# Routing of a top-4 mixture of experts: order of choice, gather and last mixer product

## What was changed

The choice of four is marked by `match_replace` and a comparison instead of indices, a comparison with them, and a sum. Ranks count from 1, so that one subtraction falls away. `half_logits`, `turn_z` and `gather_first` now handle one half at a time, and are placed inside P7 and P4; the choice of tile 0 moves ahead of P4 on VectorE. Three products with zeros stand behind the first gather. The two PSUM banks of the first gather change places, and the blocks of `xg` are signalled one by one.

```diff
-            pool.iota(slot_no[:, :, :], pattern=[[0, 2], [1, CAP]], base=0, channel_multiplier=0,
+            pool.iota(slot_no[:, :, :], pattern=[[0, 2], [1, CAP]], base=1, channel_multiplier=0,
...
             for k in range(KD // 2):
-                ins = act.activation(xg[:, k, :, :], turn_ps[:, k * P:(k + 1) * P].rearrange("p (i j) -> p i j", i=2),
-                                     ACT.Identity, bias=cols[:, 41 + k:42 + k], scale=cols[:, 33 + k:34 + k])
-            ins.then_inc(xg_low, 1)
+                act.activation(xg[:, k, :, :], down_ps[:, k * P:(k + 1) * P].rearrange("p (i j) -> p i j", i=2),
+                               ACT.Identity, bias=cols[:, 41 + k:42 + k], scale=cols[:, 33 + k:34 + k]).then_inc(xg_low, 1)
             act.wait_ge(top_shift, 1)
-            act.activation(tex[:, :, :], tex[:, :, :], ACT.Exp).then_inc(top_exp, 1)
+            act.activation(gate1[:, :, :], gate1[:, :, :], ACT.Exp).then_inc(top_exp, 1)
...
+            def turn_z(t, i):
+
+                g = i if t == 0 else 1 - i
+                pe.wait_ge(z_ready, 2 * t + i + 1)
+                if t > 0:
+                    pe.wait_ge(z_taken, g + 1)
+                for k in range(4):
+                    kk = 4 * g + k
+                    mm = pe.transpose(wide[:, g, k * P:(k + 1) * P], xs[:, t, kk * P:(kk + 1) * P], ident[:, :])
+                mm.then_inc(z_turned, 1)
...
+            def gather_first(t, part):
+
+                ps = (down_ps, turn_ps)[part]
+                for k in range(4 * part, 4 * part + 4):
+                    mm = pe.matmul(ps[:, (k % 4) * P:(k % 4 + 1) * P], xs[:, t, k * P:(k + 1) * P], pick[:, t, :, :],
+                                   start=False, stop=(t == NT - 1), skip_group_check=True)
+                if t == NT - 1:
+                    mm.then_inc(gathered, 1)
+
+            def half_logits(t, g):
+
+                pe.wait_ge(z_taken, 2 * t + g + 1)
+                for i in range(4 * g, 4 * g + 4):
                     k = (i + 4 * t) % KD
...
-            product(bank_d, sum_of("wo", 3), w["T3"], 4, True).then_inc(product_done, 1)
+            product(bank_d, sum_of("wo", 3), w["T3"], 4, True, range(0, 2))
+            turn_z(0, 0)
+            turn_z(0, 1)
+            product(bank_d, sum_of("wo", 3), w["T3"], 4, True, range(2, 4)).then_inc(product_done, 1)
+            half_logits(0, 0)
+            half_logits(0, 1)
             pe.wait_ge(t_ready[3], no + 1)
             pe.wait_ge(y_d, 1)
             product(bank_d, A(1, 1), w["T4"], 4, False, range(0, 2))
-            turn_z(0)
-            product(bank_d, A(1, 1), w["T4"], 4, False, range(2, 3))
-            logits(0)
-            product(bank_d, A(1, 1), w["T4"], 4, False, range(3, 4)).then_inc(product_done, 1)
...
-            turn_z(1)
-            logits(1)
             pe.wait_ge(chosen_ready, 1)
             pe.matmul(rank0_ps, before[:, :], chosen[:, 0, :], start=True, stop=True).then_inc(rank0_done, 1)
+            product(bank_d, A(1, 1), w["T4"], 4, False, range(2, 3))
+            turn_z(1, 0)
+            product(bank_d, A(1, 1), w["T4"], 4, False, range(3, 4)).then_inc(product_done, 1)
+
             pe.wait_ge(bias_split, 1)
-            pe.wait_ge(z_ready, 4)
-            for ps in (down_ps, turn_ps):
-                clear(ps[:, :], True)
-
+            clear(down_ps)
+            half_logits(1, 0)
+            turn_z(1, 1)
+            clear(turn_ps)
             pe.wait_ge(pick_first, 1)
             pe.wait_ge(unit_normed, 2)
...
-            gather_first(0, range(KD))
+            gather_first(0, 0)
+            half_logits(1, 1)
+            gather_first(0, 1)
+            keep_busy(gate_ps, 3)
...
+            open_gate_up(0, 0)
             pe.wait_ge(pick_ready, 1)
             pe.wait_ge(unit_normed, 2 * NT)
-            gather_first(1, range(KD))
+            gather_first(1, 0)
+            gather_first(1, 1)
...
-                    if e == 0 and k == KD // 2:
-                        pe.wait_ge(xg_high, 1)
+                    if e == 0:
+                        pe.wait_ge(xg_low if k < KD // 2 else xg_high, k % (KD // 2) + 1)
...
-                if es[0] == 0:
-                    open_gate_up(0, es[0])
-                    pe.wait_ge(xg_low, 1)
-                else:
+                if es[0] != 0:
                     pe.wait_ge(xg_ready, 2 * q)
...
                 then(dve.max(top[:, t, :], logit[:, t, :]))
-                then(dve.max_index(topi[:, t, :], top[:, t, :], logit[:, t, :]))
-                then(dve.tensor_copy(topf[:, t, :], topi[:, t, 0:TOPK]))
-                then(dve.tensor_tensor(hit[:, t, :, :], expert_no.unsqueeze(1).to_broadcast([P, TOPK, NE]),
-                                       topf[:, t, :].unsqueeze(2).to_broadcast([P, TOPK, NE]), ALU.is_equal))
-                then(dve.tensor_reduce(rank1[:, t, :], hit[:, t, :, :].rearrange("p s e -> p e s"), AX.X, ALU.add))
-                dve.tensor_copy(chosen[:, t, :], rank1[:, t, :]).then_inc(chosen_ready, 1)
+                then(dve.memset(top[:, t, TOPK:], BIG))
+                then(dve.match_replace(out=rest[:, t, :], in_to_replace=top[:, t, :], in_values=logit[:, t, :],
+                                       imm_value=BIG))
+                dve.tensor_tensor(chosen[:, t, :], rest[:, t, :], logit[:, t, :],
+                                  ALU.not_equal).then_inc(chosen_ready, 1)
+
+            def pick_first_pair(t):
+                return dve.tensor_tensor(pick[:, t, :, :], slot_no[:, :, :],
+                                         rank_n[:, t, 0:2].unsqueeze(2).to_broadcast([P, 2, CAP]), ALU.is_equal)
...
-                then(dve.scalar_tensor_tensor(out=rank1[:, t, :], in0=ranks, scalar=1.0, in1=rank1[:, t, :],
+                then(dve.scalar_tensor_tensor(out=rank_n[:, t, 0:NE], in0=ranks, scalar=1.0, in1=chosen[:, t, :],
                                               op0=ALU.add, op1=ALU.mult))
-                then(dve.tensor_scalar(rank_n[:, t, 0:NE], rank1[:, t, :], 1.0, None, ALU.subtract))
...
             moments(0, 1, xs[:, 0, halves[1]])
+            norm_scale(0)
             after("wo", "P7")
             grow(1, 1, bank_d)
             dve.sem_inc(y_d, 1)
             dve.sem_inc(z_ready, 1)
-            norm_scale(0)
             moments(1, 1, xs[:, 1, halves[1]])
+            choose(0)
+            dve.wait_ge(rank0_done, 1)
+            place(0, rank0_ps)
+            pick_first_pair(0).then_inc(pick_first, 1)
             after("wo", "P4")
             grow(1, 0, bank_d, z_ready)
             moments(1, 0, xs[:, 1, halves[0]])
-            choose(0)
             norm_scale(1)
-            dve.wait_ge(rank0_done, 1)
-            place(0, rank0_ps)
-            pick_tile(0, 0).then_inc(pick_first, 1)
             choose(1)
             dve.wait_ge(rank1_done, 1)
             place(1, rank1_ps[:, 0:NE])
-            pick_tile(0, 1).then_inc(pick_ready, 1)
+            pick_first_pair(1).then_inc(pick_ready, 1)
```

More of the change, by code:

```diff
@@ L53 @@
 NEG = -1e30
+BIG = 3e38
 SW_ALPHA = 1.702
@@ L179, in build_layer @@
         top = sb("top", [P, NT, 8])
-        topi = sb("topi", [P, NT, 8], U32)
-        topf = sb("topf", [P, NT, TOPK])
-        tex = sb("tex", [P, NT, TOPK])
+        rest = sb("rest", [P, NT, NE])
         tsum = sb("tsum", [P, NT])
@@ L185, in build_layer @@
         gate1 = sb("gate1", [P, NT, NE])
-        rank1 = sb("rank1", [P, NT, NE])
         rank_n = sb("rank_n", [P, NT, ROUNDS * NE + 2])
@@ L234, in build_layer @@
         alpha_id = wrt[:, 0:4, :].rearrange("p k e -> p (k e)")
-        hit, hitg = [a.rearrange("p (t s e) -> p t s e", t=NT, s=TOPK)
-                     for a in (work[:, 0:256], work[:, 256:512])]
         wide = ctx.enter_context(nc.psum_tensor("wide", [P, 4, 512], F32))
@@ L948, in _ @@
             seven("oa", take_merged)
[L950 to L959, removed]
@@ L961, in logits, with clear @@
-            def logits(t):
-                for i in range(KD):
+            def turn_z(t, i):
[7 more added lines that the diff above has]
+                mm.then_inc(z_turned, 1)
+            def clear(ps):
+                pe.matmul(ps[:, :], zeros[:, :], bias3[:, 0:512], start=True, stop=False, skip_group_check=True)
@@ L964, in logits @@
                     k = (i + 4 * t) % KD
-                    if i % 4 == 0:
-                        pe.wait_ge(z_taken, 2 * t + i // 4 + 1)
                     mm = pe.matmul(logit_ps[t], feat[:, k, t * P:(t + 1) * P], wg[:, k, :],
-                                   start=(i == 0), stop=(i == KD - 1))
-                mm.then_inc(logits_ready, 1)
+                                   start=(i == 0), stop=(i == KD - 1), skip_group_check=True)
+                if g == 1:
+                    mm.then_inc(logits_ready, 1)
@@ new lines, in select, with gate_up_bias @@
+            def select(i, e):
+                return one_e[:, i, :] if e is None else sel3[:, e:e + 1].to_broadcast([3 * NE, CAP])
```

(49 more changed lines are left out.)

## The program it belongs to

```python
x = layer_norm(alpha * x + mixer(x))          # x: 256 tokens x 1024
logits = x @ w_router + b_router              # 32 experts
top_v, top_e = lax.top_k(logits, 4)
gates = softmax(top_v)
# each expert e, for its tokens:
gu = xb @ w_gu[e] + b_gu[e]
act = (clip(gu[:, 1024:], -7, 7) + 1) * silu_1702(min(gu[:, :1024], 7))
y = act @ w_down[e] + b_down[e]
x = layer_norm(alpha * x + sum of gate * y)
```

## Where the time went without the edit

| | |
|---|---|
| median of 3 runs | 1118.11 us |
| profiled execution: its time / span | 1115.32 us / 1113.6 us |
| PE, DVE, ACT busy | 1057.9, 316.4, 101.7 us |
| moved by DMA | 437.84 MB, mean 393 GB/s |
| P3 and P7 done, next loads issued by SyncE | 177.17 and 180.60 us |
| loads issued after P4 | 187.94, 188.31, 188.79 us |
| tile 0: choice on VectorE | 189.59 to 191.52 us |
| tile 1: choice on VectorE | 193.18 to 195.10 us |
| granted PE clock, 190 to 195 and 195 to 200 us | 0.81 and 0.85 |

### Its profile

The page is one execution under the profiler, slowest core; times in us unless marked ns, Lnnn a source line. Parts: engine busy times, 40 slices in busy tenths (PEclk is TensorE's granted clock), DMA queues, the critical chain, the costliest instruction groups (busy, mean ns, idle before and its releaser), DMA issues.

```text
span 1113.6 us, 11106 instructions
## 1 busy us (share of the span) xinstructions
PE 1057.9 (95%) x4894; PEld 506.9 (46%) x4894; DVE 316.4 (28%) x546; ACT 101.7 (9%) x167; POOL 25.3 (2%) x22
## 2 busy tenths in 40 slices
PE   9989998999999999998989999989899989999996
PEld 7845445454545454544444434343433324343442
DVE  1698887512122121212121211212121202021214
ACT  0021112110101010101010101000101001010101
POOL 3500000000000000000000000000000000000000
PEclk9999999999999999999999999999999999999998
DMA  9943796799999999999999999999999999999993
GB/s 298 412 162 141 283 416 252 307 428 427 428 431 431 431 431 430 430 429 433 428 429 431 433 429 433 428 431 431 432 430 431 426 431 431 431 430 434 427 416 134
DMA packets 28787, 437.84 MB, mean 393 GB/s; under 512 B 3616, under 2 KB 4192, under 8 KB 6624
## 3 DMA queue, kind: packets, MB, share of 16 engines
q1 hardware_dynamic: 28336, 436.86, 93.0%
q10 hardware_dynamic: 400, 0.23, 0.1%
HBM read 435.80 MB, written 1.05 MB: 392 GB/s over the span
## 4 chain that ended last, share of the span: by engine, by line
PE 53%; DMA 41%; DVE 4%; SPq 1%; issue 0%; ACT 0%; DVEq 0%
DMA arena<-in_w_gu_dram 39%; PE bank L1093 22%; PE bank L858 10%; PE bank L1136 9%; PE wide L1060 5%; DMA br_row<-in_b_router_dram 2%; PE bank L1052 2%; PE bank L1076 1%; PE bank L1104 1%; DVE gate_n L1390 1%; PE bank L1124 1%; PE bank L1028 0%; DVE arena L1303 0%; PE wide L839 0%; PE wide L1065 0%
## 5 line engine op out<-in xcount | busy, mean ns | idle before, releaser
L1093 PE MATMUL bank<-arena,feat 128*64 128x512 f32 x2048 | 473.8, 612 | 34.7 <-DMA arena<-in_w_gu_dram 34.4
L1093 PEld LDWEIGHTS bank<-arena,feat 128*64 128x64 f32 x2048 | 205.6, 141 | 287.5 <-issue 186.6
L1136 PE MATMUL bank<-arena,work 128*64 128x512 f32 x1024 | 226.8, 596 | 0.5
L1652 DVE TENSOR_SCALAR work<-bank 128x512 f32<-128x512 f32 x32 | 22.1, 691 | 419.3 <-PE bank L1093 419.3
L1136 PEld LDWEIGHTS bank<-arena,work 128*64 128x64 f32 x1024 | 70.8, 137 | 140.8 <-issue 127.8
L1684 DVE COPY feat<-bank 64x512 f32<-64x512 f32 x32 | 22.0, 689 | 236.7 <-PE bank L1124 236.7
L858 PE MATMUL bank<-arena,work 128*128 128x512 f32 x144 | 63.8, 593 | 0.0
L707 ACT ACTIVATE bank<-work 128x512 f32<-128x512 f32 x32 | 19.3, 602 | 477.6 <-DVE work L1652 477.6
L1060 PE MATMUL wide<-feat,work 128*128 128x512 f32 x128 | 59.2, 605 | 0.9 <-DVE feat L1684 0.9
L1052 PEld LDWEIGHTS bank<-work,xs 128*128 128x128 f32 x480 | 54.7, 192 | 9.4 <-issue 9.4
L1052 PE MATMUL bank<-work,xs 128*128 128x128 f32 x480 | 57.6, 278 | 0.0
(11 more groups left out here) (180 smaller groups left out, 500.9 us busy)
## 6 DMA issues: line engine op xcount, KB each, us to landing
arena<-in_w_gu_dram SPq DMA_DIRECT2D x44, 4096.0 KB, 44.1
arena<-in_w_down_dram SPq DMA_DIRECT2D x22, 4096.0 KB, 44.6
arena<-in_w_gu_dram SPq DMA_DIRECT2D x18, 2048.0 KB, 19.6
arena<-in_w_gu_dram SPq DMA_DIRECT2D x32, 1024.0 KB, 16.7
arena<-in_w_down_dram SPq DMA_DIRECT2D x9, 2048.0 KB, 18.5
arena<-in_w_down_dram SPq DMA_DIRECT2D x16, 1024.0 KB, 21.3
arena<-in_w_in_dram SPq DMA_DIRECT2D x14, 1024.0 KB, 22.5
arena<-in_w_gu_dram SPq DMA_DIRECT2D x4, 3072.0 KB, 45.0
```

The source lines that it names most:

```text
L1093: mm = pe.matmul(ps[half * CAP:(half + 1) * CAP, :], xg[:, k, i, :], w[:, col:col + 512], start=(k == 0 and j == 3), stop=(last and j < 3))
L1136: mm = pe.matmul(down_ps[part:part + CAP, :], actT[:, k % 4, k // 4, :], w[:, (k % 2) * D + half * 512:(k % 2) * D + (half + 1) * 512], st ...
L1652: dve.tensor_scalar(gate_c, gate_ps[:, :], SW_LIMIT, None, ALU.min).then_inc(gate_clamped, 1)
```

## On the chip

New time over old: 0.9945, so faster.

| | before | after |
|---|---|---|
| median of the timed executions | 1118.05 us (4) | 1111.88 us (4; 1110.50 to 1112.68) |
| ratio, 95% interval | 1 | 0.9945, 0.9932 to 0.9958 |
| profiled execution: time / span | 1115.32 / 1113.6 us | 1112.68 / 1110.9 us |
| load issued after P3 to first gate product | 177.17 to 200.69: 23.52 us | 179.38 to 197.76: 18.38 us |
| first gate product to the span's end | 912.9 us | 913.1 us |

The account below looks back on a forecast made before the run. Bound by the weight stream from the first gate product on; 18.4 us of TensorE work plus 0.7 us waits starts it 4.4 us earlier, less 0.3 us clock loss: gain 4.1 us, 1114.0 us, range 1112.7 to 1116.2 us.

Parts of the forecast that it names:

- 0.7 us of waits: On the way from P3's end to the first gate product: 0.7 us added, above all for z and pick.
- 0.3 us for a clock loss that would stay: At 190 to 200 us: some of the clock loss may stay, 0.3 us taken off the gain.
- The end moves by as much as the first gate product: At the first expert's first step, starting at 200.69 us: the kernel's end moves by as much as that step.
- Where the time comes from: Ahead of the first gate product: tile 0's choice hides under the last product, tile 1's under gather 0's second half; 4.4 us earlier.
- The sum of TensorE's work, 18.4 us: From P3's end at 177.15 us: products, transposes, logits, ranks, clears, gathers, zero products and biases together take 18.4 us.
- about half speed: Gather of tile 0 before the change: 16 records take 3.57 us, where 8 take 1.17 us later.
- The range, 1112.7 to 1116.2 us: Whole kernel: time expected within these bounds around 1114.0 us; chance of faster 0.86.
- Handed over singly, the xg blocks hold nothing up: Behind gather 1: only one block (0.38 us) can be waited for, and it hides under that gather's second half.
- P4 ends about where it did: End of P4: about unchanged, so the last three mixer slots are refilled in time.
- The way to the other side: the clock falls in P4's wait for tile 0's choice: Middle of P4: gathers, logits and first gate products at half speed, 4.4 us eaten up, about 1119 us; slower 0.03.

## Review

### Why the prediction missed its range

The main cause of the measured 6.2 us: TensorE reaches the first gate product of the first expert 5.14 us sooner after P3, the product that ends just ahead of the diff (18.38 us instead of 23.52, from the load that is issued when P3 is done), and that product starts the weight stream again, which sets the rest of the time.

The prediction had this path right and two of its terms too large: 0.7 us of waits added to a sum that held part of them already, where the trace has 0.27 us beyond that sum, and 0.3 us for a clock loss that would stay, where none stayed. With its work about 0.3 us too large, it forecast 4.1 us for a stretch that became 5.14 us shorter. This alone doesn't put the time outside the range: 1118.05 less 5.14 is 1112.9 us, just inside 1112.7 to 1116.2. About 1 us more of the measured gain is in no trace, and its cause stays open. Each point of the prediction:

- *The end moves by as much as the first gate product.* Right. From its start to the span's end it is 912.9 us before and 913.1 us after, and between 912.2 and 914.7 us in the traces of six further kernels, with starts from 194.36 to 204.86 us. The next load is issued 1.98 us after that start before and 1.91 us after, and the stream moves 430 GB/s from 260 us on in both.
- *Where the time comes from.* The direction and the path were right. Runs split the 5.14 us. Four zero products put into TensorE's wait for the pick, with nothing else changed, gave 1.51 us in the trace: the first gather then took 2.05 us instead of 3.57, all of it clock. The new choice alone in the old order gave 3.01 us, 1.5 us in the first gather, which took 2.05 us here too, and 1.5 us of shorter VectorE operations. The new order alone with the old choice gave 4.07 us. Both together give 5.14 and not 7.08, so order and choice overlap: the clock can be won only once, and most of what runs under P4 need not be short. These shares come from one trace each. The timed gains are 1.1 us (-0.1 to 2.2) for the zeros, 3.0 us (1.6 to 4.6) for the choice and 2.5 us (0.3 to 4.5) for the order, so the times alone don't say which of the two is worth more. What single steps of the new order are worth no run shows; by the traces the blocks of `xg` handed over singly take 0.70 us off the way from the second gather to the first gate product (2.05 us instead of 2.75).
- *The sum of TensorE's work, 18.4 us.* Close; the waits added to it, 0.7 us, are the step that failed. The chain after, from P3's load to the first gate product, is, with the prediction's terms in brackets, P7 3.44 (3.44), P4 3.61 (3.44), transposes 2.00 (1.7), logits 3.33 (3.4), ranks 0.14 (0.45), clears 0.44 (0.6), gathers 3.91 (4.1), zeros 0.65 (0.65), 0.60 between ranks and second gather and 0.27 of wait for z: 18.39 us. The prediction counted the biases as 0.6 us of work and then 0.7 us for waits, "above all for z and for pick". But TensorE runs the biases (0.62 us, from 195.03 us) while it waits for the pick (195.11 to 195.71 us): the same time stood in the sum twice. Biases and waits together are 0.87 us, not 1.3.
- *0.3 us for what stays of the clock's loss.* Nothing stayed; the granted clock is 1.00 in every window from 180 to 210 us, and the two gathers take 3.91 us. The slow gather of before was read as "about half speed"; at 3.57 us against 2.05 it was somewhat better, at a granted clock of 0.55 between 193.3 and 196.9 us. Waits 0.4 us, clock 0.3 us and work about 0.3 us too much are the 1.0 us between the forecast gain of 4.1 and the 5.14 us of the traces.
- *The range, 1112.7 to 1116.2 us.* The measured 1111.88 lies 0.8 us below. Beside the 1.0 us above, the timed gain of 6.2 us is 1.0 us more than the traces show. Its interval of 4.7 to 7.6 us holds 5.14, and the median of before is itself only known so far: in two later comparisons it was 1117.46 us (31 executions) and 1118.20 us (16). Whether that last microsecond is real stays open. The range left too little for it: single executions of the kernel before spread from 1113.64 to 1121.35 us.
- *Handed over singly, the xg blocks hold nothing up.* Right: the first gate product stands directly behind the second gather on the chain (195.71 + 2.05 = 197.76 us); ScalarE's blocks, from 196.91 us on, run under that gather.
- *P4 ends about where it did.* Right: its load is issued 10.77 us after P3's before and 10.61 us after.
- *The way to the other side: the clock falls in P4's wait for tile 0's choice.* It didn't. The choice took 1.1 us (186.02 to 187.14) while P4's first two steps ran on TensorE until 187.69 us; TensorE was busy for all of 185 to 195 us. With the old, longer choice in the new order TensorE did wait there, for 0.31 us, and the clock stayed at 1.00.

The zero products that the change adds had no part in the gain: without them the kernel is 5.9 us faster than before (4.4 to 7.5), its clock is 1.00 as well, and its way from P3 to the first gate product is 0.23 us shorter.

A difference of the two profiles alone would have misled. The spans differ by 2.7 us, since after lost 2.2 us ahead of the change, near 60 us: there TensorE had idled 4.02 us (3.49 in the trace of before), the granted clock between 60 and 66 us was 0.50 instead of 1.00, the scores took 3.69 us instead of 1.98, and the eight records behind them 4.31 us instead of 3.70. The windows of before and after:

```profile
60.00:66.00 6.00, 4.13 (x69) 2.79 (x70) 5.42 (x6) 2.01 (x2) 0.00 (x0) 1.00 0.89 366
```

```profile
60.00:66.00 6.00, 4.23 (x65) 3.79 (x66) 3.71 (x6) 2.02 (x2) 0.00 (x0) 0.50 0.86 357
```

The two kernels are the same at that point. Such differences ahead of the diff are as large as the gain: in the eight traces (of these two kernels and six variants of them) the load behind P3 is issued anywhere from 176.21 to 181.93 us. The two latest, 181.29 and 181.93 us, are the two traces in which VectorE's wait near the start, for the row of router biases, ends at 38.7 us; in the other six it ends between 35.2 and 36.6 us. Counting from an event in front of the diff, here the load issued after P3, takes this out: by that measure every kernel's difference lies within its timed interval.

### What to carry to other kernels

When a stream is refilled by the first consumer of a stage, count the consumer's chain from a fixed event just ahead of the edit, as TensorE's own work plus the holes that nothing fills; work that runs inside a hole is counted once. Moving a decision under the last product hides most of it, but not all whatever its length: with the old choice, 0.8 us longer, P4 still ended 0.50 us later. Shorten first the one that stays exposed, here the second tile's. Look at the granted clock of a gather that follows small products with holes between them: here filling the hole was worth 1.5 us, as much as all shorter VectorE operations in the old order, and once the new order had closed the holes three further zero products were worth nothing.

### What the runs showed of the hardware

The clock fell without a long pause. Before the first gather TensorE had transposes, logits of 32 columns and holes, idle times of its own, of 0.33 and 1.06 us, with 3.62 of 5 us busy between 190 and 195 us; the granted clock of that window was 0.81, and over the gather, 193.3 to 196.9 us, it was 0.55, so nearly all of it ran at the lower level, 1.2 GHz (16 records in 3.57 us; the second gather, behind a hole of 0.95 us, had its 16 in 2.05 us). The gather in the timeline of before, with the hole in brackets:

```profile
193.32 3.57 PE L1028 MATMUL bank<-work,xs 128*128 128x128 f32 x16 [1.06 <-DVE work L1550]
```

The kernel before with twelve zero products near 58 us, long before this place, showed the same here, a hole of 1.05 us and 3.62 us for the gather. With four zero products in the hole, which left 0.19 us of it open, or with the shorter choice, which left 0.48 us, the clock was 1.00 and the gather took 2.05 us. The Trainium skill, TensorE: Matmul & The Clock Gate, section "A second HAM failure mode: psum-queue depth-cycling", tells of a kernel whose frequent short idles between groups of products made the clock go up and down; this trace agrees in that the clock fell (0.55) and rose again (1.00 from 196.9 us on) with 1.06 us as its longest hole after 190 us.

Near 60 us the same 64 records of scores took 1.98 us in three of the eight traces and 3.40 to 3.69 us in the other five. Without zeros ahead they were fast behind idle times of 3.10 and 3.49 us and slow behind 3.96, 4.02, 4.16 and 5.32 us; no diff touches the work on either side of that idle time, only zeros were put into it. The Trainium skill, TensorE: Matmul & The Clock Gate, section "Part 1: The HAM clock gate (the "warmup" mystery)", under "What's actually happening", tells that one kernel had 6, 11 or 14 slow products in different runs, depending on the phase of the clock gate at the kernel's start. No run here repeats a kernel's trace; what the eight traces show is that code that is the same in all of them ran fast in some and slow in others.

VectorE's two-instruction `match_replace` on 128 x 32 took 92 and 176 ns, the comparison behind it 191 ns, the `memset` of four columns 0.06 us: the new choice took 1.12 us in all, from the logits to `chosen`, the old one 1.93 us.
